# Every second reload of an expert matrix issued from ScalarE's DMA queue

## What was changed

The loop on SyncE that reloads the slots takes every second matrix only. ScalarE issues the others, in a function reload_slot that it calls with the index of the matrix just used: for gate and up right after its Silu (which waits for gu_done already), for down after the copy of the next expert's hidden rows, behind a wait for dn_done. Slots, semaphores of arrival, sources and order of use are as before; the first seven loads stay with SyncE.

```diff
-            for j in range(n_slot, len(EXPERT)):
+            for j in range(n_slot, len(EXPERT), 2):
                 m, e = EXPERT[j - n_slot]
...
+            def reload_slot(used):
+                j = used + n_slot
+                if j < len(EXPERT) and (j - n_slot) % 2 == 1:
+                    act.dma_start(e_slot[j % n_slot], expert_src(*EXPERT[j])).then_inc(expert_in[j % n_slot], 16)
+
             for e in range(NE):
                 b = e % 2
                 act.wait_ge(S("gu_done"), e + 1)
                 wait(act, S("hid"), e - 1)
                 act.activation(sil[b], bank[b][0:CAP, :], ACT.Silu).then_inc(S("sil"), 1)
+                for m in range(2):
+                    reload_slot(E_AT[m, e])
                 act.wait_ge(S("hid_T"), e + 1)
                 wait(act, S("dn_done"), e - 1)
                 act.activation(hidt[b], ...).then_inc(S("hidt"), 1)
+                if e:
+                    act.wait_ge(S("dn_done"), e)
+                    reload_slot(E_AT[2, e - 1])
```

## The computation

```python
def hier_moe(h, rg_w, rg_b, re_w, re_b, w_gate, w_up, w_down):
    ...                       # two experts per token, both of one group of 8
    for e in range(N_EXPERTS):                                             # 32
        hid = jax.nn.silu(t @ w_gate[e]) * (t @ w_up[e])                   # 1024 -> 512
        acc = acc + combine[:, e:e + 1] * (hid @ w_down[e])                # 512 -> 1024
```

## The kernel as it stood

| what | value |
|---|---|
| median of 3 runs | 954.33 us (954.13 to 955.82) |
| profiled execution | 952.28 us, span 950.5 us |
| TensorE matmul busy | 813.1 us (86%) |
| ScalarE busy | 120.8 us (13%) |
| SyncE's queue (q1) | 44948 packets, 245.37 MB, 65.7% of 16 engines' span |
| ScalarE's queue (q10) | 3291 packets, 3.20 MB, 1.2% |
| gathers and scatters (q0) | 5264 packets, 5.40 MB, 1.9% |

### Its profile

One profiled execution on the slowest core, in us unless ns is written; L12 is line 12 of the kernel. 1 busy time (PEld: TensorE's weight loads), 2 busy tenths in 40 slices (PEclk: granted clock), 3 DMA queues, 4 the chain that ended last, 5 costly groups with the idle time before them and its releaser, 6 DMA issues.

```text
span 950.5 us, 9153 instructions
## 1 busy us (share of the span) xinstructions
PE 813.1 (86%) x3571; PEld 427.0 (45%) x3571; DVE 315.5 (33%) x776; ACT 120.8 (13%) x251; POOL 175.1 (18%) x214
## 2 busy tenths in 40 slices
PE   4999999977999999938998788879877969787970
PEld 3776777766676433633333333333332323333320
DVE  2099999588233330251111110111011111101114
ACT  3201112244310100100000000000000000000002
POOL 1012599613000200200111111111111111101010
PEclk9999999989555999858999998889889989989995
DMA  9873332420124553403999999999999999999924
GB/s 276 318 259 140 99 132 96 123 55 23 45 67 148 158 220 134 166 0 117 410 423 421 408 418 416 419 397 424 411 411 398 414 418 423 412 423 397 423 103 168
DMA packets 53547, 254.56 MB, mean 268 GB/s; under 512 B 8994, under 2 KB 26434, under 8 KB 40880
## 3 DMA queue, kind: packets, MB, share of 16 engines
q1 hardware_dynamic: 44948, 245.37, 65.7%
q0 software_dynamic: 5264, 5.40, 1.9%
q10 hardware_dynamic: 3291, 3.20, 1.2%
HBM read 248.96 MB, written 17.00 MB: 280 GB/s over the span
## 4 chain that ended last, share of the span: by engine, by line
PE 84%; issue 8%; DVE 4%; ACT 2%; DMA 1%; POOLq 0%; ACTq 0%; DVEq 0%
PE bank L967 26%; PE bank L676 17%; PE bank L979 12%; PE bank L886 8%; PE bank L957 3%; PE bank L866 3%; PE bank L873 3%; PE bank L973 2%; PE bank L855 1%; PE bank L968 1%; DVE region_a L1266 1%; PE bank L929 1%; DVE region_a L1387 1%; PE bank L785 1%; DMA ring<-ye_scratch 1%
## 5 line engine op out<-in xcount | busy, mean ns | idle before, releaser
L967 PE MATMUL bank<-ring,region_a 128*64 128x512 f32 x432 | 215.8, 658 | 51.6 <-issue 50.6
L968 PE MATMUL bank<-ring,region_a 128*64 128x512 f32 x432 | 218.6, 665 | 0.0
L676 PE MATMUL bank<-region_a,ring 128*128 128x320 f32 x576 | 156.3, 433 | 0.5 <-DVE region_a L1266 0.5
L967 PEld LDWEIGHTS bank<-ring,region_a 128*64 128x64 f32 x432 | 62.7, 151 | 174.7 <-issue 174.2
L1266 DVE TENSOR_TENSOR zz<-zz,bank 64x512 f32<-64x512 f32 x32 | 22.1, 690 | 339.0 <-ACT zz L1230 339.0
L676 PEld LDWEIGHTS bank<-region_a,ring 128*128 128x128 f32 x576 | 109.0, 190 | 45.9 <-DVE region_a L1266 0.7
L979 PE MATMUL bank<-ring,region_a 128*64 128x512 f32 x448 | 102.3, 598 | 0.5 <-issue 0.5
L1267 DVE SCALAR_TENSOR_TENSOR bank<-region_a,par,bank 128x256 f32<-128x256 f32 (+1 forms) x290 | 102.4, 443 | 0.0
L968 PEld LDWEIGHTS bank<-ring,region_a 128*64 128x64 f32 x432 | 63.4, 153 | 0.0
L1230 ACT ACTIVATE zz<-bank 64x512 f32<-64x512 f32 x32 | 18.9, 590 | 333.5 <-PE bank L968 333.5
L614 POOL DMA_INDIRECT ye_scratch<-yt,region_a x32 | 32.3, 1011 | 143.4 <-DVE yt L1595 139.6
(11 more groups left out here) (267 smaller groups left out, 789.8 us busy)
## 6 DMA issues: line engine op xcount, KB each, us to landing
ring<-in_expert_w_down SPq DMA_DIRECT2D x28, 2048.0 KB, 27.9
ring<-in_expert_w_gate SPq DMA_DIRECT2D x27, 2048.0 KB, 28.1
ring<-in_expert_w_up SPq DMA_DIRECT2D x27, 2048.0 KB, 23.0
ring<-in_w_in SPq DMA_DIRECT2D x9, 2048.0 KB, 20.1
region_b<-in_expert_w_gate SPq DMA_DIRECT2D x5, 2048.0 KB, 29.4
region_b<-in_expert_w_up SPq DMA_DIRECT2D x5, 2048.0 KB, 22.5
ring<-in_w_out SPq DMA_DIRECT2D x4, 2048.0 KB, 7.8
region_b<-in_expert_w_down SPq DMA_DIRECT2D x4, 2048.0 KB, 28.3
```

Of the source, the lines that this page charges most:

```text
L676: ins = pe.matmul(pt[0:m, 0:T], w[:, k, :], ht[:, k, :], start=k == 0, stop=k == KD - 1)
L967: pe.matmul(bank[b][0:CAP, :], xgt[b][:, k, :], wg[:, FE * k:FE * k + FE], **st)
L968: ins = pe.matmul(bank[b][CAP:P, :], xgt[b][:, k, :], wu[:, FE * k:FE * k + FE], **st)
```

## Measured

New time over old: 1.0067, so slower.

The changed kernel takes 961.12 us (median of 20 runs) and the kernel before 954.32 us. The ratio is 1.0067, 95% interval 1.0055 to 1.0079, so 6.4 us more on 954.32. The profiled execution took 961.33 us with a span of 959.6 us, 9.1 us over the span of before; each trace is a single execution.

The account below looks back on a forecast made before the run. The prediction took transfers of the expert matrices to bound the expert stage, with the middle unchanged and 1.2 us added at the end: 954.3 + 1.2 = 955.5 us, range 946.5 to 961 us.

Parts of the forecast that it names:

- no change: Whole kernel: time within 0.2% of before, chance 0.40; the point forecast was 955.5 us.
- Slower: Whole kernel: slower by over 0.2%, chance 0.33.
- the order at the end: Last gate or up matrix shares engines with a down matrix not needed yet: put at 1.2 us, up to 2.5 us.
- The middle: Middle of the expert stage: two matrices side by side land together, average stays one per 5.0 us, same total.
- The stage is bound by the transfers: Expert stage: transfers of expert matrices bind, DMA busy share 1.01 at 420 and 421 GB/s in two 40 us stretches.
- ScalarE's issuing: Between ScalarE's Silu and its copy: descriptors are paid where it has microseconds to spare; moment of issue not on the path.
- The other side: Over the stage's 450 us: second queue lifts half of the 3% between 420 and 433 GB/s, about 7 us faster; chance 0.27.

## Afterwards

### Why the likeliest forecast, no change, was wrong

**The time.** 955.5 us was forecast, within 0.2% as the likeliest case; measured were 961.12 us, slower by 0.67%, at the upper end of the range. Slower had been given 0.33.

**The main cause is the order at the end, and that term was forecast too small.** With every second load on the other queue, the last up matrix shares the DMA engines with the down matrix of expert 30, which is needed later, and TensorE waits for it. The prediction named this place, and put 1.2 us on it, half a matrix or 2.5 us at most. The place was right, and the size was not. When the reload of the down matrix of expert 30 alone was put back on SyncE's queue, behind the up matrix of expert 31, the kernel took 1.0027 of the time before in place of 1.0067: one load of 89 is worth 3.8 us of the 6.4. In the traces of the changed kernel and of this one TensorE reached the last gate and up product at 911.54 us with the change and at 911.60 without that load on the second queue. With the change it waited 3.55 us and then needed 8.79 us for the product; with the load put back it did not wait and needed 7.02 us. With all of the last 15 loads on SyncE's queue the kernel took 1.0035 (1.0021 to 1.0049), within the intervals the same gain as from the one load.

Two things were wrong in that term. First, half a matrix was no upper bound. The prediction itself said that two matrices side by side each take twice as long and land together. A matrix that starts together with another then lands a whole matrix later, 5.0 us at the rate of the stage, and not 2.5. With the change the two were issued at the same moment, and the up matrix landed 20.9 us after its issue in place of 17.0 with the load put back, 3.9 us later. Second, the term had no price for TensorE's clock: before the change the product after a wait of 2.67 us ran at full speed (granted clock 1.00), while behind the 3.55 us the stretch had 0.66, and the product lost 8.79 - 7.02 = 1.8 us. The length of the wait alone doesn't tell when this happens, since earlier in the trace of before a wait of 2.04 us also had slow steps behind it:
```profile
780.49 2.04 issue
...
784.18 0.78 PE bank L967
```
The Trainium skill, "DMA: Bandwidth & Descriptors", section "Queues, rings and completion order", says that each DMA engine takes turns between its queues packet by packet. The trace agrees as far as it shows this: the two matrices landed 2.4 us apart from the two queues, and about 5 us apart when both stood in one queue. So a matrix that is needed now waits for one that is needed later.

**The middle was not quite unchanged.** The prediction said that the average stays at one matrix per 5.0 us. In the stretch from 480 to 880 us the engines were held to the same share by expert loads (97.1% by one queue, 97.0% by two) and brought 160.73 MB before and 159.04 MB after. By engine time per MB, 97.1% of 400 us / 160.73 MB = 2.416 us before and 97.0% of 400 us / 159.04 MB = 2.440 us after, which is 1.0% more. With the one load put back it was 97.0% of 400 us / 159.34 MB = 2.435 us, and with all reloads on ScalarE's queue alone 97.1% of 400 us / 160.49 MB = 2.420 us. The 0.27% that stayed with the one load put back, 2.6 us, has the same sign, but not clearly the same size: 1.0% of the 445 us of 89 loads would be 4.4 us, an estimate from these rows. With matrices halved over two queues the time was 1.0075, halved on one queue 1.0049, those intervals overlap, and nearly half of the difference of their traces is the slower clock in the last product. The traces are single executions, and why the rate would fall isn't settled: this part of the cause is supported, not shown.

**What held.** The stage is bound by the transfers (DMA share 1.01 over the stretches from 480 to 840 us before the change, 1.00 to 1.01 after it), and ScalarE's issuing cost nothing that the runs show: with all 89 reloads issued by ScalarE the kernel took 954.28 us, 1.0014 of the time before (0.9996 to 1.0032).

**The other side.** The forecast had a chance of 0.27 for faster, by a second queue that fills gaps in the rate; 414 GB/s became 409. The section "Issuing engines are not separate DMA queues" of the same page of the Trainium skill says that DMAs of different issuers run on the same 16 engines and interleave, so that more issuers save only the time of issuing. The trace agrees that nothing is gained (97.1% of the engines before, 49.0% + 48.0% after). Here it costs 0.67%.

### What to carry to other kernels

In this kernel transfers are the limit and come in the order of use. A second queue added no rate (409 GB/s in place of 414) and broke that order, so a matrix needed now shared with one needed later. In the middle the engines stay busy all the same, and only the average counts; at the end the late landing is paid in full. In such a case keep at least the last loads on one queue in the order of use, price the sharing at up to a whole matrix and not half of one (5.0 us here, of which 3.9 were measured), and add the slower clock behind the wait. Before a change of issuer, look whether the issuing engine was ever late: with 28 us from issue to landing, over five matrices in line, it was not.

### What the runs showed that was not expected

- Halving the loads costs even on one queue: the kernel took 1.0049 of the time before (1.0029 to 1.0069). Engine time per MB was 97.7% of 400 us / 159.21 MB = 2.455 us against 2.416 with whole matrices. The queue of that kernel in the same stretch:
```profile
q1 hardware_dynamic: 21865, 159.21, 97.7%
```
- The 16 engines don't finish together. At the end of the kernel before, the mean share falls in steps, and TensorE had to wait for the last engines (the last up matrix landed at 908.3 us): from 905 to 910 us 0.47, from 910 to 915 us 0.20, about three engines' worth.
```profile
905.00:910.00 5.00, 2.33 (x14) 1.30 (x14) 0.75 (x1) 0.38 (x1) 0.99 (x1) 1.00 0.47 199
```
- Small transfers wait longer beside two filled queues. A scatter of an expert's rows took 8.2 us to landing before and 12.4 us after the change, in the stretch from 480 to 880 us; neither was on the chain there. With halved matrices, and so packets of half the size (21865 in place of 11041 for about the same MB), it was 6.6 us beside one queue and 8.2 beside two. First before, then after the change:
```profile
ye_scratch<-yt,region_a POOLq DMA_INDIRECT x26, 8.2
```
```profile
ye_scratch<-yt,region_a POOLq DMA_INDIRECT x25, 12.4
```
